# Where layer two prepares the next section's norm: conv blocks 4 to 10, or block 8 to the layer norm

### Which function is being tuned?

```python
def conv_branch(proj, dw_w, dw_b, ln_g, ln_b):
    u, g, xq, gate = jnp.split(
        proj, [BRANCH_WIDTH, 2 * BRANCH_WIDTH, 2 * BRANCH_WIDTH + XATTN_WIDTH], axis=-1)
    glu = u * jax.nn.sigmoid(g)
    y = lax.conv_general_dilated(
        glu, dw_w[:, None, :].astype(glu.dtype), window_strides=(1,),
        padding=[(CONV_WIDTH - 1, 0)], dimension_numbers=('NWC', 'WIO', 'NWC'),
        feature_group_count=BRANCH_WIDTH) + dw_b.astype(glu.dtype)
    y = jax.nn.silu(layernorm(y, ln_g, ln_b))
    return y, xq, gate
...
    for i in range(DEPTH):
        h = rmsnorm(x, norm_pre_g[i])
        j = i // N_MIXERS
        if i % N_MIXERS == 0:
            branch, xq, gate = retention_branch(h @ ret_w_in[j], positions)
            w_out = ret_w_out[j]
        else:
            branch, xq, gate = conv_branch(h @ conv_w_in[j], conv_dw_w[j], conv_dw_b[j],
                                           conv_ln_g[j], conv_ln_b[j])
            w_out = conv_w_out[j]
        xa = memory_attention(xq, mem_k, mem_v)
        y = jnp.concatenate([branch, xa], axis=-1) * jax.nn.silu(gate)
        x = x + rmsnorm(y @ w_out, norm_post_g[i])
```

### What does the change do?

The four loads move from blocks 4 to 7 to blocks 8 to 11. The first two rows' square and scaling move from blocks 6 and 7 to blocks 10 and 11, the other two from blocks 8 and 9 to behind the last conv sums and behind the layer norm's `ln_join`. The transposes move from blocks 7 to 10 to block 11, the two places just named and the layer norm's second block. The amount of work is the same.

```diff
--- before.py
+++ after.py
@@ -380,10 +380,10 @@
             e.mem_scores(1, k, 2 * cb + 1)
         if cb >= 2:
             e.ln_sum(k, cb - 2)
-        if after is not None and 4 <= cb < 8:
-            e.norm_load(after[0], after[1], cb - 4)
-        if after is not None and 6 <= cb < 10:
-            e.norm_square(after[0], after[1], cb - 6)
+        if after is not None and cb >= 8:
+            e.norm_load(after[0], after[1], cb - 8)
+        if after is not None and cb >= 10:
+            e.norm_square(after[0], after[1], cb - 10)
         if cb < 8:
             e.gate_in(k, 4 + cb)
         if cb < 4:
@@ -395,22 +395,30 @@
             e.glu_load(k, cb + 3)
         if 1 <= cb < 5:
             e.mem_turn(1, k, cb - 1)
-        if after is not None and 6 <= cb < 10:
-            e.norm_row(after[0], after[1], cb - 6)
+        if after is not None and cb >= 10:
+            e.norm_row(after[0], after[1], cb - 10)
         if after is not None and after[0] == 0 and cb in (8, 9):
             e.rope_angle(after[1], cb - 8)
         if after is not None and after[0] == 0 and cb == 11:
             e.rope(after[1])
-        if after is not None and 7 <= cb < 11:
-            e.norm_turn(after[0], after[1], cb - 7)
+        if after is not None and cb == 11:
+            e.norm_turn(after[0], after[1], 0)
     e.ln_sum(k, 10)
     e.conv_cast(k, 11)
     gate(1)
     e.ln_sum(k, 11)
+    if after is not None:
+        e.norm_square(after[0], after[1], 2)
+        e.norm_turn(after[0], after[1], 1)
+        e.norm_row(after[0], after[1], 2)
     gate(1)
     e.ln_split(k)
     gate(1)
     e.ln_join(k)
+    if after is not None:
+        e.norm_square(after[0], after[1], 3)
+        e.norm_turn(after[0], after[1], 2)
+        e.norm_row(after[0], after[1], 3)
     gate(1)
     e.ln_stats(k)
     for i in range(8):
@@ -418,6 +426,8 @@
         if i == 0:
             e.ln_std(k)
         e.ln_block(k, i)
+        if i == 1 and after is not None:
+            e.norm_turn(after[0], after[1], 3)
     e.mem_values(1, k)
     e.ln_block(k, 8)
```

### Where does the old version spend its time?

One profiled execution on the slowest core, in us unless ns is written; L12 is line 12 of the kernel. 1 busy time (PEld: TensorE's weight loads), 2 busy tenths in 40 slices (PEclk: granted clock), 3 DMA queues, 4 the chain that ended last, 5 costly groups with the idle time before them and its releaser, 6 DMA issues.

```text
span 2472.8 us, 49364 instructions; the slowest of 8 cores (2445.3 to 2472.8 us)
## 1 busy us (share of the span) xinstructions
PE 2249.9 (91%) x14896; PEld 1113.5 (45%) x14896; DVE 1284.0 (52%) x3054; ACT 1287.4 (52%) x2657; POOL 462.2 (19%) x844
## 2 busy tenths in 40 slices
PE   3688799999999989999998998989999999999997
PEld 1344354555545455555544443434434344443443
DVE  1246364665747466564635555444554346554445
ACT  3467464655647465564725446354554535446353
POOL 2344143341424234142400000000000000000000
PEclk9889899999999999999999999999999999999999
DMA  8996786475648466654768575775847668476673
GB/s 234 259 260 212 220 197 187 165 186 191 168 158 223 170 175 169 215 155 159 209 208 233 174 235 151 230 211 185 248 134 242 193 199 249 129 247 182 203 215 137
DMA packets 189294, 489.45 MB, mean 198 GB/s; under 512 B 21744, under 2 KB 121328, under 8 KB 163184
## 3 DMA queue, kind: packets, MB, share of 16 engines
q1 hardware_dynamic: 165152, 469.63, 61.4%
q0 software_dynamic: 22160, 15.84, 5.0%
q10 hardware_dynamic: 1728, 0.83, 0.1%
HBM read 436.85 MB, written 80.94 MB: 209 GB/s over the span
## 4 chain that ended last, share of the span: by engine, by line
PE 56%; DMA 12%; DVE 10%; ACT 10%; issue 8%; SPq 2%; POOL 1%; ACTq 1%; DVEq 0%; POOLq 0%
PE psum L860 31%; PE psum L1089 17%; DMA G<-glu_s 3%; PE psum L966 3%; PE psum L866 2%; DMA WS<-wv_s 2%; DMA glu_s<-stage 2%; DMA convT<-ret_w_in 2%; ACT P L1539 2%; DVE convT L1228 1%; DMA convT<-ret_w_out 1%; ACT hb L1365 1%; DVE CW L1198 1%; ACT hb L1393 1%; ACT z L1456 1%
## 5 line engine op out<-in xcount | busy, mean ns | idle before, releaser
L860 PE MATMUL psum<-hT,WS 128*128 128x512 bf16 x4128 | 954.2, 382 | 27.6 <-DVE stage L1191 7.1
L860 PEld LDWEIGHTS psum<-hT,WS 128*128 128x128 bf16 x4128 | 388.4, 98 | 511.7 <-issue 98.2
L1089 PE MATMUL psum<-WS,yT 128*128 128x512 bf16 x2048 | 465.3, 383 | 9.6 <-DVE convT L1334 5.1
L860 PE MATMUL psum<-WS,hT 128*128 128x384 bf16 (+1 forms) x2080 | 428.1, 358 | 25.0 <-DMA WS<-wv_s 13.8
L1596 POOL TENSOR_TENSOR small<-small,mhalf 128x1 f32<-128x1 f32 x132 | 79.1, 600 | 1480.5 <-DVE small L1342 996.3
L1089 PEld LDWEIGHTS psum<-WS,yT 128*128 128x128 bf16 x2048 | 200.7, 99 | 240.9 <-issue 18.3
L860 PEld LDWEIGHTS psum<-WS,hT 128*128 128x128 bf16 x2080 | 199.2, 99 | 198.3 <-issue 37.7
L1334 DVE TENSOR_TENSOR convT<-psum,gpost 128x512 f32<-128x512 f32 x128 | 88.4, 691 | 246.3 <-ACT junk L1365 245.7
L966 PE MATMUL psum<-G,CW 128*32 128x512 bf16 x3072 | 189.3, 389 | 23.3 <-DMA G<-glu_s 23.0
L1619 POOL TENSOR_TENSOR QK<-G 128x512 bf16<-128x512 f32 x128 | 162.7, 1271 | 220.0 <-DVE G L1180 219.7
L1447 ACT ACTIVATE yT<-psum 128x512 bf16<-128x512 f32 x256 | 151.6, 593 | 93.0 <-PE psum L860 92.2
(11 more groups left out here) (102 smaller groups left out, 2729.5 us busy)
## 6 DMA issues: line engine op xcount, KB each, us to landing
WS<-wo_s SPq DMA_DIRECT2D x60, 1024.0 KB, 5.7
WS<-wfm_s SPq DMA_DIRECT2D x54, 1024.0 KB, 7.1
G<-glu_s SPq DMA_DIRECT2D x384, 135.0 KB, 6.0
WS<-wug_s SPq DMA_DIRECT2D x48, 1024.0 KB, 5.7
X<-x SPq DMA_DIRECT2D x64, 512.0 KB, 8.0
X<-xm_s SPq DMA_DIRECT2D x64, 512.0 KB, 7.6
WS<-wqk_s SPq DMA_DIRECT2D x28, 1024.0 KB, 7.5
WS<-wv_s SPq DMA_DIRECT2D x28, 768.0 KB, 6.6
```

The costliest lines, as they stand in the source:

```text
L860: ins = t.matmul(out, lhsT=l, rhs=r, start=(i == 0), stop=(i == len(pairs) - 1))
L1089: ins = t.matmul(bank(b), lhsT=yT[:, OUT_ROWS[8 * h + i], h_cols(c)], rhs=w_tile(w)[:, i, :], start=(h == 0 and i == 0), stop=(h == 1 and ...
```

### What were the times without the change?

| | before |
|---|---|
| median of 3 runs | 2479.04 us (2477.36 to 2776.59) |
| profiled execution: own time; span of its slowest core | 2474.37 us; 2472.8 us |
| spans of the eight cores | 2445.3 to 2472.8 us |
| TensorE (PE) busy | 2249.9 us, 91% of the span |
| VectorE (DVE); ScalarE (ACT) busy | 1284.0 us, 52%; 1287.4 us, 52% |
| GpSimd (POOL) busy | 462.2 us, 19% |
| granted TensorE clock, mean by core | 0.98 to 0.985 of full |
| chain that ended last, by engine | PE 56%, DMA 12%, DVE 10%, ACT 10%, issue 8% |
| one section of layer two, 1615 to 1641 us (end of the long blocks) | PE busy 23.47 of 26.00 us, ACT 15.55, DMA share 1.00 |
| the same, 1641 to 1665 us (blocks 8 to 11) | PE busy 20.64 of 24.00 us, ACT 12.89, DMA share 0.56, PE clock 0.93 |
| the same, 1665 to 1689 us (layer norm) | PE busy 22.24 of 24.00 us, ACT 16.81, DMA share 0.40 |

### What happened to the run time?

Run time went up by 0.57%.

| | before | changed |
|---|---|---|
| median of four runs | 2478.20 us | 2494.72 us |
| ratio, 95% interval | | 1.0057 (1.0031 to 1.0082) |
| profiled execution: own time; slowest span | 2474.37; 2472.8 us | 2493.23; 2491.7 us |
| PE, DVE, ACT busy | 2249.9, 1284.0, 1287.4 us | 2249.2, 1285.4, 1290.1 us |

What follows compares the result with a forecast made beforehand. The prediction took TensorE to bound the kernel (2249.9 of 2472.8 us busy), so only its idle time in layer two could move the end. 28 us saved less 21 us added made 7 us faster: 2472 us, between 2457 and 2490.

Steps and rivals of the forecast that it cites:

- the saving: Layer two's TensorE waits for copies and normalised rows: about 4 us a section to go, 28 us in all.
- the 21 us of the sum: New TensorE waits in layer two from the rows' later places: about 3 us a section, 21 us in all.
- Moving the loads behind nearly all copies takes away most of the wait for copies: Layer two's conv: row loads queued behind nearly all input copies should remove most of TensorE's 20.9 us wait.
- the 20.9 us: TensorE's wait for the conv's input copies in layer two before the change, most of it expected to go.
- The 9.0 us for normalised rows go: Layer two: TensorE's 9.0 us of waits for normalised rows vanish with the rows' old places.
- About 4 us a section saved: Layer two's waits for copies and normalised rows: about 4 us less in each section, 28 us in all.
- About 3 us a section added: Blocks 10, 11 and layer norm: 2 us at a transpose, 0.5 to 1 us split sums, 0.5 us VectorE steps.
- the second row's transpose: Late in layer two's section: TensorE was estimated to wait 2 us for it, by a count of ScalarE work.
- Half a microsecond behind the logarithm for VectorE's steps: Layer norm: one or two 1.22 us VectorE steps in the chain that frees banks add 0.5 us a section.
- The strongest way to the other side: Rows 2 and 3 hold ScalarE 3 us each before the sums: 6 us a section, copies' wait halved, 2495 us.

### Why was the prediction wrong?

The prediction was 2472 us, 7 us faster: 28 us of TensorE's waits saved in seven sections, 21 us of new ones. The kernel took 2494.72 us against 2478.20 us, 1.0057 times as long.

The step that failed is the saving. In the mean of the eight cores TensorE's waits for normalised rows fell by 9.2 us over layer two, but its waits for the conv's copies rose by 6.8 us: 2.4 us saved, not 28. The new waits came to 22.5 us, about the 21 us of the sum.

The main cause of the measured loss is those new waits, from the late rows on ScalarE (a row is 128 tokens of the next section's normalised input). Each row needs a square (1.05 us), a trip to VectorE and GpSimd in which ScalarE idles 1.03 us, and a scaling (1.15 us). Row 1 now falls in the last conv block, and row 2 between the last sums of the layer norm and their split, where ScalarE's next work is on TensorE's path. From block 11 to the matmuls on the split sums a section takes 14.5 us for 10.3 us. With the squares and trips left out and the scalings cut to 64 columns, it took 11.5 us, and the whole section 149.4 us, against 152.4 us changed and 149.5 us before.

Point by point:

- **"Moving the loads behind nearly all copies takes away most of the wait for copies": wrong, and the step that failed.** It took the row loads for the cause of the 20.9 us. They are a part of it: with row loads of 32 KB and not 512 KB at the new place, 19.5 us of wait are left, 1 us less than the 20.5 us before (means of the cores). At the new place they add to it: 27.3 us. The loads' old place did cost 3 us a section in blocks 4 to 8; with three of four loads put back there, those blocks returned from 27.2 to 30.3 us. But the new place is beside the copies of blocks 10 and 11, in blocks that last 4 us and not 6, and block 10 waits for its copies even in the last section, which has no row loads: 1.6 us before. With the loads put back, blocks 9 and 10 fell from 11.6 to 9.4 us; with loads of 32 KB at the new place, to 9.9 us. So 2.2 us of the 3.0 us that the early blocks won are lost there. I had counted the removed waits and not asked what the loads meet at their new place.
- **"The 9.0 us for normalised rows go": right.** 1.1 us is left on the core where 9.0 us were read.
- **About 4 us a section saved: too high.** Blocks 0 to 10 together won 2.9 us, and that includes the time of four rows' transposes, about 1.8 us, which only moved.
- **About 3 us a section added: the right mechanism and the right size for the waits.** In seven sections TensorE waits 12.5 us for the last cast of the conv (none before), 4.8 us more for the split sums and 5.2 us more for a gate's bank: 3.2 us a section. The stages from block 11 on grew by more, 4.2 us up to the split sums, 0.5 us to the logarithm and 1.0 us behind it, as the transposes came along, 0.45 us each, and in the first of these stages 0.5 us of lowered clock. The place was missed: the wait was foreseen at the second row's transpose, and it came earlier, at the last sums. VectorE's cast of conv block 11 was ready to run 3.5 us before it ran. It stood behind the mean of row 1, which waited for ScalarE's square, and a multiplication of 1.23 us into hT.
- **"Half a microsecond behind the logarithm for VectorE's steps": the size was 1.0 us, and the cause another.** With the multiplications cut to an eighth nothing moved. The last row's transposes take one of the four banks that carry TensorE through ScalarE's logarithm and exponential, and TensorE idles 1.58 us; with these transposes moved four of the layer norm's blocks on, that wait falls to 0.30 us and 1.22 us appear at the memory values. Two chains of like length may meet there; both were never shortened together, so this stays open.
- **The strongest way to the other side, given as 2495 us**, was rows 2 and 3 holding up the sums in full, 6 us a section, and the wait for copies only halved. That the time came to this number is luck. Its own terms make 42 us of waits less 19 to 20 us saved, about 2502 us from the 2479 us of before, and neither size was met: the new waits were 3.2 us a section, and the copies' wait grew. It was left out of the stated range, which ended at 2490 us.
- **The clock was left out of the sum.** Where TensorE had waited for block 10's copies, its matmuls took 3.51 us in one section, for 1.91 us at the full clock; over layer two the lowered clock took 14.3 us for 10.9 us before. With a gate tile put between square and scaling the waits fell by 6.0 us and the clock's share rose by 5.0 us.

VectorE's queue kept its order: the cast started only behind the waiting mean, at 1658.76 us for data that were there at 1655.3 us. The Trainium skill, "TensorE: Matmul & The Clock Gate", in the section "Architectural detail: the array is 16× 32×32, not 1× 128×128", says that ScalarE's and VectorE's queues are strictly first in, first out; the trace agrees.

### What carries over to other kernels?

Work taken off a crowded stretch is to be priced where it lands, by the slack of every engine's queue there: a row that costs ScalarE 3.2 us with its trip needs a stretch in which that engine idles as long, and instructions that only wait (a mean, a power) hold up what stands behind them. Row loads of 512 KB made the conv's copies late at both places, 3 us a section in blocks 4 to 8 and 2.2 us in blocks 9 and 10. Before a wait is booked as saved, ask how much of it stays when its supposed cause is gone. A section without the work in question, here the last one, is a free control: it showed 9.7 and 10.3 us for the stages, and 1.6 us of waiting for block 10's copies with no row load near, before anything was run. And one core is a sample: the copies' wait differed by 11 us between the cores of one run.

### What did the runs show of the hardware?

- A switch of ScalarE's function table cost little more than the load itself. In the changed kernel, core 5, the stretch around the logarithm reads:

```profile
1670.33 0.60 ACT L1457 ACTIVATE yT<-psum 128x512 bf16<-128x512 f32 x1 [0.36 <-PE psum L870]
...
1670.95 1.28 ACT L1499 ACT_TABLE_LOAD   x1
...
1672.24 0.72 ACT L1499 ACTIVATE VAR<-RSTD,eps 128x512 f32<-128x512 f32 x1
```

  The gaps on both sides are 0.02 and 0.01 us, so a switch takes 1.31 us. Over the 384 loads on the eight cores the gaps are 0.018 and 0.012 us in the median. The Trainium skill, "ScalarE: Activation LUTs", section "What ACT_TABLE_LOAD costs", gives 1283 ns for the load and 1380 ns for a drain, 2.66 us in all; the first agrees, the second does not show here, and the measurement decides.
- With row loads of 512 KB beside copies of 135 KB TensorE waited 27.3 us for copies in layer two; with 32 KB in their place it waited 19.5 us, the queue's order being the same (means of the eight cores; 27.0 and 15.5 us on core 5).
- After an idle stretch of 2.77 us TensorE's granted clock was 0.50 (1.2 GHz), and the 32 matmuls of a conv block took 3.51 us and not 1.91 us. In the changed kernel the idle time before block 10 was 3.7 us in the mean where the block ran at the lowered clock (2.5 to 5.9 us) and 1.9 us where it didn't (0.7 to 3.5 us); the ranges overlap, so the length of that one wait doesn't decide it.
